# First mixer's sample part: woven heads, four state buffers, an SSD loop one sequence ahead, and a later reload of X

### What does this kernel compute?

```python
def hgrn_and_ssd(...):          # one sequence, chunk of 4 tokens
    # HGRN2 head (chunked gated linear attention), state s0: 128 x 128
    g = jnp.cumsum(log_f, axis=2)
    q_dec, k_inv, k_end = q * jnp.exp(g), k * jnp.exp(-g), k * jnp.exp(g_last - g)
    o = tril(q_dec @ k_inv.T) @ v + q_dec @ s
    s = exp(g_last) * s + k_end.T @ v
    # o = rmsnorm(o) * silu(g_raw)
    # Mamba-2 SSD head, state s: 64 x 128, after a causal convolution of 4 taps
    y = y_intra + (c * exp(cum)) @ s
    s = chunk_decay * s + x_end.T @ b
```

### Which lines change?

Each head has a buffer of its own for its states; the loads of the first two start in the prompt part and those of the other two at its end. The instruction streams of three engines are woven: the projections and gates of head h+1 stand inside head h. Four sequences' state updates share one matmul and one PSUM bank, with two buffers for the spread values. The convolution buffers are moved and made four. The SSD loop prepares the next sequence's transposes and spread operands before the present one's products, has four output buffers in place of two, and X is reloaded behind it. Some semaphores are merged.

```diff
-HS_A = "q g f1 f2 f3 lf v eg en ee kt " + " ".join("c%d" % i for i in range(4)) + " o sq l e"
+def woven(pattern):
+    first = [n[:-1] for n in pattern.split() if n[-1] == "+"]
+    out = ["%s/0" % n for n in first]
+    for h in range(4):
+        out += ["%s/%d" % (n.rstrip("+"), h + (n[-1] == "+")) for n in pattern.split() if n[-1] != "+" or h < 3]
+    return " ".join(out)
+HS_P = woven("kt sc q+ g+ f+ v+ " + " ".join("i%d" % i for i in range(16)) + " u0 u1 sq u2 u3")
+HS_D = woven("qd ki gs ke sm w0 w1 s0 s1 s2 s3 w2 f1+ s4 s5 s6 s7 w3 fa+ kv+ s8 s9 s10 s11 gg+ rs s12 s13 s14 s15 on oa")
+HS_A = woven("eg en ee kt c0 c1 c2 c3 q+ g+ f1+ o sq f2+ f3+ lf+ v+ l e")
...
-        QV, KV, LF, GG, T1, T2, O32a, O32b, GTa, GTb, RSTD = [aTf[:, i * 512:(i + 1) * 512] for i in range(11)]
-        O32, GT = [O32a, O32b], [GTa, GTb]
-        SST = aTf[:, 5632:6656].rearrange("p (h v) -> p h v", h=4)
-        S0H = [aTf[:, 6656 + 2048 * i:8704 + 2048 * i].rearrange("p (s v) -> p s v", s=16) for i in range(2)]
...
-        VBLK = Wob[0:64, 9984:11008].rearrange("p (s v) -> p s v", s=4)
+        VBLK = [Wob[0:64, 9984 + 512 * i:10496 + 512 * i].rearrange("p (s v) -> p s v", s=4) for i in range(2)]
...
-        XB = aTf[:, 6656:10816].rearrange("p (c n) -> p c n", c=8)
+        XB = [aTf[:, 5248 + 112 * i:5360 + 112 * i] for i in range(4)]
...
-        SNEWf = SST.rearrange("p h v -> p (h v)")
-        SNEW = [SNEWf[:, 512 * i:512 * i + 512].rearrange("p (a n) -> p a n", a=4) for i in range(2)]
+        SNEW = [aTf[:, c:c + 512].rearrange("p (a n) -> p a n", a=4) for c in (5632, 6144, 0, 512)]
...
+                    e.wait_ge(hoD.s, hoD.n(15, "on"))
+                    e.wait_ge(hoE.s, hoE.n(15, "oa"))
+                    for h in range(2):
+                        e.dma_start(out=S0H[h], in_=hs0[:, h].rearrange("s k v -> k s v")).then_inc(ld_sh[h], 16)
...
-            for h in range(2):
-                e.dma_start(out=S0H[h], in_=hs0[:, h].rearrange("s k v -> k s v")).then_inc(ld_sh[h], 16)
-            e.dma_start(out=X[0:64, 16, :], in_=xscr[2048:2112, :]).then_inc(ld_xt, 16)
+            e.dma_start(out=X[0:64, 16, :], in_=xscr[2048:2112, :]).then_inc(ld_cs0, 16)
+            for h in range(2, 4):
+                e.wait_ge(ld_sh[h % 2], 16)
+                e.dma_start(out=S0H[h], in_=hs0[:, h].rearrange("s k v -> k s v")).then_inc(ld_sh[h % 2], 16)
             for h in range(4):
                 e.wait_ge(hsD.s, hsD.n(h, "s15"))
-                e.dma_start(out=hgs[:, h].rearrange("s k v -> k s v"), in_=S0H[h % 2]).then_inc(st_sh[h % 2], 16)
-                if h < 2:
-                    e.wait_ge(st_sh[h], 16)
-                    e.dma_start(out=S0H[h], in_=hs0[:, h + 2].rearrange("s k v -> k s v")).then_inc(ld_sh[h], 16)
+                if h >= 2:
+                    e.wait_ge(st_sh[h % 2], 16)
+                e.dma_start(out=hgs[:, h].rearrange("s k v -> k s v"), in_=S0H[h]).then_inc(st_sh[h % 2], 16)
+            e.wait_ge(st_sh[1], 16 * 2)
+            for sq in range(3):
+                e.dma_start(out=SNAT[sq], in_=ss0[sq].rearrange("(a b) p n -> (b p) a n", b=2)).then_inc(ld_sn[sq], 16)
             e.wait_ge(bsA.s, bsA.n(0, "v1"))
             e.dma_start(out=cvs.rearrange("s j f -> (s j) f"), in_=CVOUT).then_inc(st_out, 16)
-            e.wait_ge(bsA.s, bsA.n(0, "s7"))
-            e.wait_ge(bsD.s, bsD.n(0, "d7"))
-            for sq in range(4):
-                if sq == 2:
-                    e.wait_ge(st_out, 16 * 14)
-                e.dma_start(out=SNAT[sq], in_=ss0[sq].rearrange("(a b) p n -> (b p) a n", b=2)).then_inc(ld_sn[sq], 16)
+            e.wait_ge(st_out, 16 * 14)
+            e.dma_start(out=SNAT[3], in_=ss0[3].rearrange("(a b) p n -> (b p) a n", b=2)).then_inc(ld_sn[3], 16)
             for sq in range(16):
-                e.dma_start(out=X[:, sq, :], in_=xscr[sq * 128:(sq + 1) * 128, :]).then_inc(ld_xb, 16)
                 e.wait_ge(msD.s, msD.n(0, "n%d3" % sq))
-                e.dma_start(out=sss[sq].rearrange("(a b) p n -> (b p) a n", b=2), in_=SNEW[sq % 2]).then_inc(st_sn[sq % 2], 16)
+                e.dma_start(out=sss[sq].rearrange("(a b) p n -> (b p) a n", b=2), in_=SNEW[sq % 4]).then_inc(st_sn[sq % 4], 16)
                 if sq + 4 < 16:
                     e.wait_ge(msP.s, msP.n(0, "t%d" % sq))
                     e.dma_start(out=SNAT[sq % 4], in_=ss0[sq + 4].rearrange("(a b) p n -> (b p) a n", b=2)).then_inc(ld_sn[sq % 4], 16)
+            for tt in range(16):
+                e.dma_start(out=X[:, tt, :], in_=xscr[tt * 128:(tt + 1) * 128, :]).then_inc(ld_xb, 16)
...
+        def pe_front_s(e, h):
+            w = W_BASE[("s", 0)] + h * 4
+            pe_fm(e, w, 0, 2048, 64).then_inc(hsP.at(h, "q"), 1)
+            pe_fm(e, w + 1, 1, 2048, 64).then_inc(hsP.at(h, "g"), 1)
+            pe_fm(e, w + 2, 2, 2048, 64).then_inc(hsP.at(h, "f"), 1)
+            w_ready(e, w + 3)
+            pe_tm(e, w + 3, PS[3][0:64, 0:128], 16, True, True).then_inc(hsP.at(h, "v"), 1)
+        def pe_hgrn_s(e):
+            ab_end(e)
+            pe_front_s(e, 0)
+            for h in range(4):
+                e.wait_ge(hsD.s, hsD.n(h, "ke"))
+                e.transpose(out=PB[4][0:64, 0:128], in_=KE[:, 0:64], identity=ident[:, :]).then_inc(hsP.at(h, "kt"), 1)
+                e.matmul(PS[5][0:64, 0:64], lhsT=KI[:, 0:64], rhs=QD[:, 0:64], start=True, stop=True).then_inc(hsP.at(h, "sc"), 1)
+                if h < 3:
+                    e.wait_ge(hsA.s, hsA.n(h, "v"))
+                    pe_front_s(e, h + 1)
+                e.wait_ge(hsD.s, hsD.n(h, "sm"))
+                e.wait_ge(hsA.s, hsA.n(h, "kt"))
+                e.matmul(PS[6][:, 0:64], lhsT=VT[0:64, h % 2, 0:128], rhs=STm[0:64, 0:64], start=True, stop=False, skip_group_check=True)
+                for sq in range(16):
+                    if sq % 4 == 0:
+                        e.wait_ge(hsA.s, hsA.n(h, "c%d" % (sq // 4)))
+                    e.matmul(PS[6][:, sq * 4:sq * 4 + 4], lhsT=S0C[sq // 4 % 2][:, sq % 4, :], rhs=QD[:, sq * 4:sq * 4 + 4],
+                             start=False, stop=True, skip_group_check=True).then_inc(hsP.at(h, "i%d" % sq), 1)
+                for k in range(4):
+                    e.wait_ge(hsD.s, hsD.n(h, "w%d" % k))
+                    if k >= 2:
+                        e.wait_ge(hsD.s, hsD.n(h, "s%d" % (4 * k - 5)))
+                    e.matmul(PS[(5, 7)[k % 2]][:, :], lhsT=KEt[0:64, 0, :], rhs=VBLK[k % 2], start=True, stop=True).then_inc(hsP.at(h, "u%d" % k), 1)
+                    if k == 1:
+                        e.wait_ge(hsA.s, hsA.n(h, "sq"))
+                        e.matmul(PS[4][:, 0:64], lhsT=ones_bf[:, :], rhs=QD[:, 0:64], start=True, stop=True).then_inc(hsP.at(h, "sq"), 1)
...
+            def state_t(sq):
                 e.wait_ge(ld_sn[sq % 4], 16 * (sq // 4 + 1))
                 if sq >= 2:
                     e.wait_ge(msA.s, msA.n(0, "s%d" % (sq - 2)))
-                bt_ = (0, 4)[sq % 2]
                 for a in range(4):
-                    i = e.transpose(out=PS[bt_][:, a * 128:(a + 1) * 128], in_=SNAT[sq % 4][:, a, :], identity=identF)
+                    i = e.transpose(out=PS[(0, 4)[sq % 2]][:, a * 128:(a + 1) * 128], in_=SNAT[sq % 4][:, a, :], identity=identF)
                 i.then_inc(msP.at(0, "t%d" % sq), 1)
+            state_t(0)
+            for sq in range(16):
+                if sq + 1 < 16:
+                    state_t(sq + 1)
...
+        def act_hgrn_s(e):
+            ab_end(e)
+            e.wait_ge(st_out, 16 * 13)
+            act_front_s(e, 0, 0)
+            act_front_s(e, 0, 1)
+            for h in range(4):
+                p = h % 2
+                e.wait_ge(hsD.s, hsD.n(h, "gg"))
+                e.activation(out=T1[p], in_=GG[p], func=AF.Exp).then_inc(hsA.at(h, "eg"), 1)
+                e.activation(out=T2[p], in_=GG[p], func=AF.Exp, scale=-1.0).then_inc(hsA.at(h, "en"), 1)
+                e.wait_ge(hsD.s, hsD.n(h, "gs"))
+                e.activation(out=T2[p], in_=T2[p], func=AF.Exp).then_inc(hsA.at(h, "ee"), 1)
+                e.wait_ge(hsP.s, hsP.n(h, "kt"))
+                e.activation(out=KEt[0:64, 0, :], in_=PB[4][0:64, 0:128], func=AF.Copy).then_inc(hsA.at(h, "kt"), 1)
+                e.wait_ge(ld_sh[h % 2], 16 * (h // 2 + 1))
+                for k in range(4):
+                    if k >= 2:
+                        e.wait_ge(hsP.s, hsP.n(h, "i%d" % (k * 4 - 5)))
+                    e.activation(out=S0C[k % 2], in_=S0H[h][:, k * 4:k * 4 + 4, :], func=AF.Copy).then_inc(hsA.at(h, "c%d" % k), 1)
+                if h < 3:
+                    act_front_s(e, h + 1, 0)
+                e.wait_ge(hsP.s, hsP.n(h, "i15"))
+                e.activation(out=O32[p], in_=PS[6][:, 0:64], func=AF.Copy).then_inc(hsA.at(h, "o"), 1)
+                e.wait_ge(hsA.s, hsA.n(h, "o"))
+                e.activation(out=QD[:, 0:64], in_=O32[p], func=AF.Square).then_inc(hsA.at(h, "sq"), 1)
+                if h < 3:
```

(173 more changed lines are left out.)

94 lines of the change are left out of this document (5 added, 89 removed).

### What did one profiled run look like?

One profiled execution on the slowest core, in us unless ns is written; L12 is line 12 of the kernel. 1 busy time (PEld: TensorE's weight loads), 2 busy tenths in 40 slices (PEclk: granted clock), 3 DMA queues, 4 the chain that ended last, 5 costly groups with the idle time before them and its releaser, 6 DMA issues.

```text
span 3343.6 us, 48405 instructions; the slowest of 8 cores (3316.8 to 3343.6 us)
## 1 busy us (share of the span) xinstructions
PE 2811.0 (84%) x15950; PEld 1486.4 (44%) x16089; DVE 1351.3 (40%) x2478; ACT 1066.2 (32%) x2127; POOL 504.7 (15%) x758
## 2 busy tenths in 40 slices
PE   6999998667675434699999999999878886899999
PEld 3545554444343222355455555455433333454554
DVE  4222245667776534322222422223455655122225
ACT  3201135555564232211012411012566664210112
POOL 2100001233444311000000010000122221000000
PEclk9999999678787655699999999999999998999999
DMA  6512325635463175742041051141556663640402
GB/s 146 91 20 40 49 74 103 93 72 106 83 110 78 60 160 98 208 78 33 7 69 30 1 86 26 19 67 61 137 93 140 152 145 114 154 77 7 67 13 104
DMA packets 172016, 273.56 MB, mean 82 GB/s; under 512 B 21160, under 2 KB 80720, under 8 KB 171776
## 3 DMA queue, kind: packets, MB, share of 16 engines
q0 software_dynamic: 75536, 137.47, 26.4%
q1 hardware_dynamic: 95088, 129.28, 12.2%
q10 hardware_dynamic: 1152, 3.70, 0.4%
HBM read 347.29 MB, written 60.57 MB: 122 GB/s over the span
## 4 chain that ended last, share of the span: by engine, by line
PE 71%; DVE 10%; issue 7%; ACT 6%; DMA 4%; POOL 2%; DVEq 0%; ACTq 0%; SPq 0%; POOLq 0%
PE ps L912 19%; PE ps L898 19%; PE ps L886 18%; PE ps L990 3%; PE ps L1264 2%; PE ps L1240 1%; PE ps L1010 1%; DVE aT L2501 1%; PE ps L1152 1%; PE ps L852 1%; DMA Wr<-ab_w_vg 1%; DMA Wr<-ffn_w_in 1%; DVE X L2577 1%; DMA X<-xp 1%; DMA sss<-aT 1%
## 5 line engine op out<-in xcount | busy, mean ns | idle before, releaser
L886 PE MATMUL ps<-hT,Wr 128*128 128x448 bf16 (+1 forms) x3520 | 707.3, 344 | 12.5 <-DMA Wr<-ffn_w_in 9.7
L898 PE MATMUL ps<-hT,Wr 128*128 128x448 bf16 (+1 forms) x3520 | 703.2, 343 | 4.0 <-DMA Wr<-ffn_w_in 4.0
L2309 DVE TENSOR_TENSOR aT<-sg,ps 128x448 bf16<-128x448 f32 (+1 forms) x440 | 261.6, 595 | 996.3 <-PE ps L898 983.9
L1632 ACT ACTIVATE sg<-ps 128x448 f32<-128x448 f32 (+1 forms) x440 | 230.0, 523 | 1355.5 <-PE ps L886 1355.4
L912 PE MATMUL ps<-Wo,aT 128*128 128x512 bf16 x2922 | 648.1, 379 | 3.7
L886 PEld LDWEIGHTS ps<-hT,Wr 128*128 128x128 bf16 x3520 | 345.1, 98 | 302.5 <-issue 23.2
L898 PEld LDWEIGHTS ps<-hT,Wr 128*128 128x128 bf16 x3520 | 344.9, 98 | 288.9 <-issue 9.4
L912 PEld LDWEIGHTS ps<-Wo,aT 128*128 128x128 bf16 x2992 | 292.6, 99 | 341.6 <-issue 2.1
L2318 DVE SCALAR_TENSOR_TENSOR X<-ps,X 128x512 f32<-128x512 f32 (+1 forms) x272 | 188.0, 691 | 386.6 <-PE ps L912 382.7
L687 POOL DMA_DIRECT2D Wr<-ffn_w_in x176 | 94.0, 539 | 1476.2 <-PE ps L886 1320.6
L990 PE MATMUL ps<-hT,Wr 128*128 128x512 bf16 x495 | 135.7, 440 | 11.6 <-DMA Wr<-ab_w_in 4.1
(11 more groups left out here) (435 smaller groups left out, 2958.6 us busy)
## 6 DMA issues: line engine op xcount, KB each, us to landing
Wr<-ffn_w_in POOLq DMA_DIRECT2D x176, 256.0 KB, 4.7
xscr<-X SPq DMA_DIRECT2D x64, 512.0 KB, 2.7
X<-xscr SPq DMA_DIRECT2D x64, 512.0 KB, 5.9
Wr<-ab_w_in POOLq DMA_DIRECT2D x108, 256.0 KB, 6.5
Wo<-ffn_w_out POOLq DMA_DIRECT2D x8, 2816.0 KB, 24.1
Wr<-gla_w_vg POOLq DMA_DIRECT2D x64, 256.0 KB, 5.6
X<-xp SPq DMA_DIRECT2D x16, 512.0 KB, 24.6
Wr<-ab_w_vg POOLq DMA_DIRECT2D x32, 256.0 KB, 10.3
```

The costliest lines, as they stand in the source:

```text
L886: i = e.matmul(PS[bg][:, 0:n], lhsT=Wr[w % 8][:, c, :], rhs=hT[:, c, t0:t0 + n], start=(c == 0), stop=(c == 7))
L898: i = e.matmul(PS[bg + 1][:, 0:n], lhsT=Wr[(w + 1) % 8][:, c, :], rhs=hT[:, c, t0:t0 + n], start=(c == 0), stop=(c == 7))
L1632: e.activation(out=sg[p % 2][:, 0:n], in_=PS[6 - (p % 2) * 2][:, 0:n], func=AF.Silu).then_inc(ff_s.at(p, "silu"), 1)
L2309: e.tensor_tensor(out=aT[:, jl, t0:t0 + n], in0=sg[p % 2][:, 0:n], in1=PS[7 - (p % 2) * 2][:, 0:n], op=ALU.mult).then_inc(ff_m.at(p, "mul" ...
```

### What were the times without the change?

| what | us |
|---|---|
| median of 3 runs | 3347.95 |
| profiled execution, its own time | 3345.16 |
| its span (slowest core) | 3343.6 |
| TensorE busy | 2811.0 (84%) |
| VectorE busy | 1351.3 (40%) |
| ScalarE busy | 1066.2 (32%) |
| GpSimd busy | 504.7 (15%) |
| granted TensorE clock, mean of the slowest core | 0.908 |

### What did the forecast say?

Between the first mixer's prompt part and layer 0's second SwiGLU, latencies and transfers were taken to set the time, TensorE mostly idle at half clock. 25 + 5.6 + 12 - 3 = 40 us off 3347.95 gives 3308, 8 in 10 within 3288 to 3330.

### Did it help?

The edit saved 1.1% of the run time.

The changed kernel runs in 0.9894 of the time before, 95% interval [0.9847, 0.9941]: 3307.24 and 3311.90 us, and 0.9894 x 3347.95 = 3312 us. The median over all four executions is 3472.17 us, outside the predicted 3288 to 3330, because in two of them the cores of one die ran at a clock of 0.78 to 0.81 and took 3632.44 and 3746.11 us; the comparison, and all that follows, leaves such executions out.

A forecast was written before the change was run, and what follows sets the result against it.

The forecast's parts named there:

- The sum: Whole kernel: 25 + 5.6 + 12 - 3 = 40 us off 3347.95, giving 3308 us.
- Heads: First mixer's four heads, 95.5 us: first costs some 10 us, woven period 15 in place of 22.2; about 25 us gained.
- Convolution: Convolution stage after the heads: its buffers no longer share memory with state stores, so the 5.61 us wait goes.
- SSD loop: Loop of 16 sequences, 55.2 us: no X reload, four output buffers, transposes ahead; 3.45 to 2.7 us each, 12 us gained.
- Given back: Start of layer 0's second SwiGLU: X's 8 MB reload runs beside its first weights; 3 us allowed as loss.
- The other side: Early state loads delay prompt's last residual tiles, reload starves SwiGLU's first weights, each over 20 us; ends at 3360 us.

### Why was the prediction right on the sum and wrong on some of its terms?

**The main cause.** The change acts on a stretch of some 200 us in which TensorE was granted 0.50 of its clock on the slowest core, the 1.2 GHz level, and the engines waited for one another and for transfers. The four heads gave 27.7 of the 37.7 us that the mean span of the eight cores fell: from the first head's decays to the last head's state update 86.5 us passed before and 58.8 after. With the heads unwoven again this was 66.8, and with the old state updates as well 81.6. So, in this order, the weaving gave 8.0 us, the new update path 14.8 (one product for four updates, a second spread buffer, and the norm's product moved ahead of the last updates, not tried apart), and the loads that start in the prompt part, with a buffer for each head, 4.9. The largest single piece is the new update path: a head's period went from 22.2 us to 18.2 by it, and to 14.3 by the weaving.

**The sum.** Forecast were 40 us off, to 3308; measured were 0.9894 [0.9847, 0.9941] of the time before, 3312 us, with 3307.24 and 3311.90 in two executions, and 37.7 us in the mean span. The range of 3288 to 3330 holds these. That the sum came out so close is in part luck: heads and give-back were both forecast too small, by some 3 and 5 us, and these errors have opposite signs.

**Heads, forecast 25 us, measured 27.7.** The mechanism was right: latencies set a head's time, and its period was put at 15 us and measured at 14.3. That ScalarE's table changes keep it above VectorE's busy time held as well; after the change two table loads of 1.28 us a head lie on the chain that ended last, and VectorE is busy 35.60 / 4 = 8.9 us a head. The forecast saw weaving and batching as one term. Of the two, the new update path was the larger, by 14.8 to 8.0. That the first head would cost only its front, some 10 us, held too. What was missed is that weaving wants the second head's weights earlier: that head took 17.4 us and not 14.3. The weights landed in 17.8 us there (median), beside 2 MB of head states and a small piece of X. They were as slow before the change, 15.9 us, but then the first head stood for its states and nothing waited for them; and in the unwoven kernel the second head took 18.6 us on every core, with no such wait.

**Convolution, forecast 5.6 us, measured 4.4.** The wait for the state stores went as said.

**SSD loop, forecast 12 us, measured 10.7.** The size came out, 2.7 us a sequence forecast and 44.5 / 16 = 2.8 measured, but the reason did not. The forecast called 2.7 us TensorE's bound. No row gives that bound: TensorE was busy 2.2 us a sequence before and 34.69 / 16 = 2.2 after. What stands above this is largely the loads of states, for which TensorE waited 9.8 us on the slowest core and 8.8 in the mean of all eight. The forecast also named four output buffers as one of three reasons, and with X out of the loop they were not needed: with two, the loop took 42.4 us. What counted was that X's traffic and the order of the engines' work were changed together. With X inside and the rest changed the loop took 53.7 us, with X out and no look-ahead 52.0, against 55.2 before. Either alone gave 1.5 to 3.2 us, both together 10.7.

**Given back: the term that was mis-sized.** The step read that X's 8 MB run beside the SwiGLU's first weights and that 3 us should be allowed; the 3 us were worked out from nothing. Measured were 4.2 us more before the SwiGLU's first matmul and 3.7 in its first 200 gate matmuls, 7.9 in all. With the reload held until the SwiGLU was some 30 us under way both went (4.0 + 78.7 us, as 4.1 + 78.6 before), and a weight tile landed in 7.7 us and not 17.0. The forecast had the contention right; what sets its size is the share of the DMA engines that the weights get, and this was one half. Over 11 us in which the sync engine's queue held X and GpSimd's the weights, they moved 515 and 514 packets; in 11 us with the reload held back GpSimd's queue moved 1136. The Trainium skill, "DMA: Bandwidth & Descriptors", section "Queues, rings and completion order", says that each DMA engine goes round the queues that have work, a packet at a time. The trace agrees, with 514 packets to 515. So a queue full of loads that nobody needed soon took half of the packets from those that TensorE waited for, and these took more than twice as long to land.

The move of X, taken by itself, was nearly neutral by the stages: 9.2 us gained in the loop, 7.8 lost behind it. This loss was avoidable.

**The other side.** The way to a slower kernel, early state loads that delay the prompt part's last tiles, was not seen: the first head's decays came 1.9 us earlier, at 1188.0 us, and at 1186.4 to 1192.4 in six more kernels with these loads, against 1189.9 before. The starved weights did occur, at 8 us and not over 20.

### What carries over to other kernels?

In a stretch bound by latencies, count the rounds in which two engines wait for each other (spread, product, update), give each producer a second buffer and one wider product, and start the head's last chain before its last updates; here these together were worth more than weaving whole stages. When traffic is moved out of a loop, look at what is loaded where it lands, and let it wait for the first use of the loads that it would meet. Two limits that lie close together must both go: test each alone before crediting either.

### What did the runs show of the hardware?

- One product of 512 columns took 0.58 us of TensorE at the lower clock level. Four of 128 columns took 0.64 us as a group in a head's first round, and 0.95 to 1.03 in the later ones; why these are longer stays open. The gain was in VectorE's round that waited on them, which shrank from 2.38 to 1.63 us.
- Where the sync engine's queue and GpSimd's both had work, they moved 515 and 514 packets in 11 us. An X packet carried twice the bytes of a weight packet (1.87 MB against 0.95) for about the same engine time (51.4% against 54.4%), so that the DMA engines moved 257 GB/s, against 188 with the weights alone, while a 256 KB weight load landed in 17.0 us and not 7.7: the throughput was better and the wait worse.
- The loop without the look-ahead took 52.0 to 52.1 us on each of the eight cores, while with the look-ahead it took 42.8 to 46.9, and this on cores that were all granted 0.50 of the clock as well: free of transfer waits the time repeats to 0.1 us, and with them it does not.
